# Last projection tile by tile, sample K and V in column groups, first x tile ahead of two constants

## The diff under test

The last projection goes by tiles: in the last head group, blocks 0 to 2 of tiles 0 and 1 and block 3 of tile 0 take the places between the attention tiles, then come the rest and the tiles 2, 3, 8, 4, 5, 6, 7, each with its four blocks in a row. The sums with h1 run one attention tile later than before. h1 is loaded in whole tiles of 1 MB into four places (0 and 1 first, 2 and 3 after the first block 1 is added), where h2 and y are then made. All four weight blocks have buffers of their own. The partial sum of squares is scaled per tile, and the scaling and the store of the last tile go in halves. The K and V of the 32 sample rows are computed as four column groups side by side. At the start, the first x tile is issued ahead of `ident` and `gvec`, a first activation runs ahead of the x tiles, 70 warming matmuls take the place of 100, and the first transposes of the own rows stand ahead of `PKN(0)`.

```diff
+        ht = [A.at(HB0 + 8192 * i, [128, D], F32) for i in range(4)]
...
+        WOB = [wbuf[WN["z", 3] % 2], wz, wq, wbuf[WN["q", 3] % 2]]
+        WOB_FREE = [("zu", 3, 2, 3), ("sz", 3, 2), ("oz", 2, 8), ("qu", 3, 2, 3)]
+
+        OBO = [(0, 0), (1, 0), (0, 1), (1, 1), (2, 0), (2, 1), (3, 0), (3, 1)] + [(blk, s) for s in (2, 3, 8, 4, 5, 6, 7) for blk in range(4)]
...
+        OTILES = (0, 1, 2, 3, 8, 4, 5, 6, 7)
+        PLACE = {s: n % 4 for n, s in enumerate(OTILES)}
...
-                    b = pick("tr", "xtr", ph, slot, half)
+                    b = take(6 + half, "xtr", ph, slot, half) if (ph, slot) == ("m", 0) else pick("tr", "xtr", ph, slot, half)
...
-            for _ in range(100):
+            for _ in range(70):
                 e.matmul(psum[7][:, 0:128], lhsT=ident[:, :], rhs=ident[:, :], start=True, stop=True)
+
+            XU(0)
             for h in range(4):
                 PKN(h)
                 if h == 0:
                     PLG(1, (0,))
-                XU(3 * h)
+                else:
+                    XU(3 * h)
...
-                project(b, hkvT, slot * 128, T, wtile("kv"), 0, 512, "kvp", slot)
+                if T == 32:
+                    quarters(b, hkvT, slot * 128, wtile("kv"), 0, 16).then_inc(*done("kvp", slot))
+                else:
+                    project(b, hkvT, slot * 128, T, wtile("kv"), 0, 512, "kvp", slot)
...
                     if g == 3 and s >= 2:
-                        OB(0, *HS[s - 2])
+                        OB(*OBO[s - 2])
                     if s < 8:
                         SC2(g, s + 1)
                     PV(g, s)
-            OB(0, *HS[7])
-            OB(0, *HS[8])
-            for blk in range(1, 4):
-                for s, T in HS:
-                    OB(blk, s, T)
+            for blk, s in OBO[7:]:
+                OB(blk, s)
...
+            act(rs3[:, 0:1], one1[:, :], AF.Square).then_inc(*done("table"))
...
-                    if g == 3 and s >= 2:
-                        H2A(0, *HS[s - 2])
+                    if g == 3 and s >= 3:
+                        H2A(*OBO[s - 3])
...
+            def Y(s):
+                T = HS[s][1]
                 e.wait_ge(*at("rs3", s))
-                stt(h2[:T, :, s, :], h2[:T, :, s, :], rs3[:T, s:s + 1], gfin[:T, :].rearrange("p (a b) -> p a b", b=512),
-                    ALU.mult, ALU.mult).then_inc(*done("y", s))
...
+                for half in range(2):
+                    c = slice(1024 * half, 1024 * half + 1024)
+                    stt(ht[PLACE[s]][:T, c], ht[PLACE[s]][:T, c], rs3[:T, s:s + 1], gfin[:T, c], ALU.mult, ALU.mult).then_inc(*done("y", s, half))
+
+            for blk, s in OBO[6:]:
+                H2A(blk, s)
+                if (blk, s) == (3, 1):
+                    e.wait_ge(*at("gfin"))
+                    Y(0)
+                if blk == 0:
+                    Y(OTILES[OTILES.index(s) - 1])
+            Y(7)
...
-            e.dma_start(out=ident[:], in_=ident_d).then_inc(*dma("cst", "ident"))
-            e.dma_start(out=gvec[:], in_=gvec_d).then_inc(*dma("cst", "first"))
             for t, rows, T in PLOADS:
+                if t == 1:
+                    e.dma_start(out=ident[:], in_=ident_d).then_inc(*dma("cst", "ident"))
+                    e.dma_start(out=gvec[:], in_=gvec_d).then_inc(*dma("cst", "first"))
                 e.dma_start(out=xf[t][:], in_=rows).then_inc(*dma(XF["p", t], "p", t))
...
+            e.wait_ge(*at("qe", 3, 2, 3))
+            for n, s in enumerate(OTILES):
+                T = HS[s][1]
+                if n == 2:
+                    e.wait_ge(*at("h2", 1, 0))
+                if n >= 4:
+                    e.wait_ge(*at(f"yout{PLACE[s]}", OTILES[n - 4]))
+                e.dma_start(out=ht[PLACE[s]][:T, :], in_=h1s[s * 128:s * 128 + T, :]).then_inc(*dma(f"ht{PLACE[s]}", s))
+                if n == 2:
                     e.dma_start(out=gfin[:], in_=gfin_d).then_inc(*dma("gfin"))
```

More of the change, by code:

```diff
@@ L242, in build_program @@
         RB = A.alloc([128, 1056], F32)
-        junk3 = A.at(H2 - 1024, [128, 512], BF16)
-        assert A.lo <= H2 - 1024
+        assert A.lo <= H2 - 512
         A.setrange(H2 - 512, HB0)
@@ L250, in build_program @@
         Ep, Es, qT, sz = (E0p, E1p), (E0s, E1s), (qT0, qT1), (sz0, sz1)
[L253 to L256, removed]
+        ht = [A.at(HB0 + 8192 * i, [128, D], F32) for i in range(4)]
+        wz = A.at(H2 - 512 + 6656, [128, 16, 512], BF16)
+        wq = A.at(H2 - 512 + 6656 + 16896, [128, 16, 512], BF16)
+        gfin = A.at(R3 + 14592, [128, D], F32)
+        junk3 = A.at(R3 + 14592 + 8192, [128, 512], BF16)
         def slotT(i):
@@ L290, in build_program @@
             WL.append((("q", g), [(w_in_b[:, 512 * g:512 * (g + 1)], 0)], ("qu", g, 2, 3)))
-        for blk in range(4):
-            WL.append((("ob", blk), [(w_out_b[:, 512 * blk:512 * (blk + 1)], 0)], ("ob", blk, 8)))
         WN = {name: n for n, (name, _, _) in enumerate(WL)}
+        WOB = [wbuf[WN["z", 3] % 2], wz, wq, wbuf[WN["q", 3] % 2]]
[3 more added lines that the diff above has]
+        PLACE = {s: n % 4 for n, s in enumerate(OTILES)}
         def wtile(*name):
@@ L751, in PV, with OB @@
                 freed[7] = ("ld", g, s)
-            def OB(blk, s, T):
+            def OB(blk, s):
+                T = HS[s][1]
                 if s == 0:
-                    e.wait_ge(*at(f"w{WN['ob', blk] % 2}", "ob", blk))
+                    e.wait_ge(*at(f"wob{blk}", blk))
                 if blk == 0:
                     e.wait_ge(*at("oz", 3, s))
-                b = pick("ob" if blk else "proj", "ob", blk, s)
+                b = pick("ob" if OBO.index((blk, s)) >= 7 else "proj", "ob", blk, s)
                 if T == 32:
-                    quarters(b, ozT, s * 128, wtile("ob", blk), 0, 16).then_inc(*done("ob", blk, s))
+                    quarters(b, ozT, s * 128, WOB[blk], 0, 16).then_inc(*done("ob", blk, s))
                 else:
-                    project(b, ozT, s * 128, T, wtile("ob", blk), 0, 512, "ob", blk, s)
+                    project(b, ozT, s * 128, T, WOB[blk], 0, 512, "ob", blk, s)
                 freed[b] = ("h2", blk, s)
@@ L1037, in scalar @@
                         e.wait_ge(*at("va", "n", slot - 2))
-                    act(kvf[ki][:T, :], psum[b][:T, :], AF.Copy, scale=rs2[:T, slot:slot + 1]).then_inc(*done("kvfA", slot))
+                    if T == 32:
+                        for j in range(4):
+                            ins = act(kvf[ki][0:32, 128 * j:128 * j + 128], psum[b][32 * j:32 * j + 32, 0:128], AF.Copy, scale=rs2[0:32, slot:slot + 1])
+                        ins.then_inc(*done("kvfA", slot))
+                    else:
+                        act(kvf[ki][:, :], psum[b][:, :], AF.Copy, scale=rs2[:, slot:slot + 1]).then_inc(*done("kvfA", slot))
                 e.wait_ge(*at("kvf" + side(slot), slot))
@@ L1080, in DEN, with SQ3, norm3 @@
                 act(r[:, 0:4 * T], r[:, 0:4 * T], AF.Exp, scale=-1.0).then_inc(*done("rd", g, s))
-            def SQ3(blk, s, T):
+            def SQ3(blk, s):
+                T = HS[s][1]
                 e.wait_ge(*at("h2", blk, s))
-                if blk or s:
-                    e.wait_ge(*at("ss3", *divmod(blk * 9 + s - 1, 9)))
-                act(junk3[:T, :], h2[:T, blk, s, :], AF.Square, accum_out=ss3[:T, s, blk:blk + 1]).then_inc(*done("ss3", blk, s))
+                if (blk, s) != OBO[0]:
+                    e.wait_ge(*at("ss3", *OBO[OBO.index((blk, s)) - 1]))
+                act(junk3[:T, :], ht[PLACE[s]][:T, 512 * blk:512 * (blk + 1)], AF.Square, accum_out=ss3[:T, s, blk:blk + 1]).then_inc(*done("ss3", blk, s))
+            def norm3(s):
+                T = HS[s][1]
+                e.wait_ge(*at("ss3b", s))
+                e.wait_ge(*at("ss3", 3, s))
+                act(rs3[:T, s:s + 1], ss3[:T, s, 3:4], AF.Ln, scale=1.0 / D, bias=ss3b[:T, s:s + 1]).then_inc(*done("rs3l", s))
+                e.wait_ge(*at("rs3l", s))
+                act(rs3[:T, s:s + 1], rs3[:T, s:s + 1], AF.Exp, scale=-0.5).then_inc(*done("rs3", s))
             SILU(0)
@@ L1094, in scalar @@
                     DEN(g, s)
-                    if g == 3 and s >= 2:
-                        SQ3(0, *HS[s - 2])
+                    if g == 3 and s >= 3:
+                        SQ3(*OBO[s - 3])
                     if g < 3 and s == 4:
                         SILU(g + 1)
[L1099 to L1111, removed]
+            for blk, s in OBO[6:]:
+                SQ3(blk, s)
+                if blk == 3:
+                    norm3(s)
         def vector(e):
@@ L1439, in OZ, with H2A @@
                    sz[g % 2][:, :, s * 128:s * 128 + T], ALU.mult).then_inc(*done("oz", g, s))
-            def H2A(blk, s, T):
-                m = blk * 9 + s
+            def H2A(blk, s):
+                T = HS[s][1]
                 b = bank("ob", blk, s)
+                h = ht[PLACE[s]]
                 e.wait_ge(*at("ob", blk, s))
```

(61 more changed lines are left out.)

## The computation

```python
# layer 1: gated linear attention (GLA), 4 heads
xn = rmsnorm(x, g_norm_a); q, k, v, r, glow = split(xn @ w_in_a)
o, S = gla_chunked(q, k, v, log_sigmoid(glow @ w_gate_up + b_gate) / 16, s0)
h1 = x + (rmsnorm(o, g_onorm) * silu(r)) @ w_out_a
# shared K and V, once
k, v = split(rmsnorm(h1, g_norm_kv) @ w_kv)             # 2048 x 512
# layer 2: sliding-window attention, 32 query heads on 4 K/V heads
q, z = split(rmsnorm(h1, g_norm_b) @ w_in_b)
o = sink_attention(q, k, v)                             # window 128, ALiBi, sinks
h2 = h1 + (o * silu(z)) @ w_out_b                       # the last projection, 2048 x 2048
y = rmsnorm(h2, g_final)
```

## Where the time went without the edit

| what | value |
|---|---|
| median of 3 runs | 1285.57 us (1284.95 to 1288.98) |
| profiled execution, time / span of its slowest core | 1285.9 / 1284.4 us |
| TensorE busy / VectorE / ScalarE | 1220.4 / 562.7 / 558.7 us |
| chain that ended last, by engine | PE 88%, DMA 4%, ACT 3%, issue 2%, DVE 1% |
| TensorE busy from 0 to 10, 10 to 62, 62 to 135 us | 0.00, 33.74, 69.43 us |
| TensorE busy from 860 to 1140, 1140 to 1180, 1180 to 1267 us | 278.56, 40.00, 86.67 us |
| TensorE and VectorE busy from 1267 to 1285 us | 0.00 and 8.34 us |

### One profiled run, no edit

The page is one execution under the profiler, slowest core; times in us unless marked ns, Lnnn a source line. Parts: engine busy times, 40 slices in busy tenths (PEclk is TensorE's granted clock), DMA queues, the critical chain, the costliest instruction groups (busy, mean ns, idle before and its releaser), DMA issues.

```text
span 1284.4 us, 23701 instructions; the slowest of 8 cores (1279.7 to 1284.4 us)
## 1 busy us (share of the span) xinstructions
PE 1220.4 (95%) x8606; PEld 658.2 (51%) x8606; DVE 562.7 (44%) x947; ACT 558.7 (43%) x1143; POOL 93.6 (7%) x126
## 2 busy tenths in 40 slices
PE   2899999999999999999999999999999999999994
PEld 1565674554464455445544444456655555554442
DVE  3564442135424622561356455532245454555236
ACT  6565434145416631661453334421137364766222
POOL 0000010001000100010001111100000000000001
PEclk9999999999999999999999999999999999999997
DMA  8978684552855574485539999738644456546978
GB/s 250 192 155 148 130 110 97 66 64 85 132 67 66 142 123 62 85 169 78 64 102 190 188 183 187 140 52 132 82 56 76 58 67 93 66 75 128 152 141 276
DMA packets 110776, 151.90 MB, mean 118 GB/s; under 512 B 5448, under 2 KB 84872, under 8 KB 108440
## 3 DMA queue, kind: packets, MB, share of 16 engines
q0 software_dynamic: 84016, 88.65, 47.6%
q1 hardware_dynamic: 26360, 61.60, 17.7%
q10 hardware_dynamic: 288, 0.14, 0.0%
HBM read 193.58 MB, written 29.10 MB: 173 GB/s over the span
## 4 chain that ended last, share of the span: by engine, by line
PE 88%; DMA 4%; ACT 3%; issue 2%; DVE 1%; DVEq 0%; SPq 0%; POOL 0%; ACTq 0%; POOLq 0%
PE ps L344 28%; PE ps L702 17%; PE ps L520 9%; PE ps L647 7%; PE ps L439 3%; PE ps L407 3%; ACT arena L792 3%; PE ps L737 2%; PE ps L451 2%; DMA sb_wbuf<-w_in_a 2%; DMA arena<-xw 2%; PE ps L357 2%; PE ps L345 2%; PE ps L667 2%; PE ps L715 1%
## 5 line engine op out<-in xcount | busy, mean ns | idle before, releaser
L1116 DVE TENSOR_TENSOR arena<-ps,arena 128x512 f32<-128x512 f32 (+8 forms) x344 | 193.6, 569 | 483.1 <-PE ps L521 151.2
L344 PE MATMUL ps<-sb_wbuf,arena 128*128 128x512 bf16 (+1 forms) x1710 | 388.1, 379 | 0.0
L792 ACT ACTIVATE arena<-arena 128x512 bf16<-128x512 f32 (+9 forms) x363 | 263.8, 750 | 276.7 <-DVE arena L1116 209.2
L792 ACT ACTIVATE arena<-ps 128x512 bf16<-128x512 f32 (+9 forms) x343 | 176.4, 553 | 334.5 <-PE ps L345 105.4
L344 PEld LDWEIGHTS ps<-sb_wbuf,arena 128*128 128x128 bf16 (+1 forms) x1710 | 163.4, 98 | 199.6 <-issue 11.0
L702 PE MATMUL ps<-arena,sb_wbuf 128*128 128x384 bf16 (+1 forms) x1440 | 230.0, 313 | 0.0
L702 PEld LDWEIGHTS ps<-arena,sb_wbuf 128*128 128x128 bf16 x1440 | 138.4, 98 | 83.0 <-issue 12.0
L520 PE MATMUL ps<-arena,sb_wbuf 128*128 128x384 bf16 (+1 forms) x720 | 128.1, 330 | 0.0
L1116 DVE TENSOR_TENSOR arena<-ps,sb_gvec 128x512 bf16<-128x512 bf16 (+4 forms) x142 | 105.0, 777 | 46.8 <-PE ps L358 30.1
L1116 DVE TENSOR_TENSOR arena<-arena 128x1024 bf16<-128x1024 bf16 (+3 forms) x120 | 72.8, 613 | 62.5 <-ACT arena L792 58.5
L647 PE MATMUL ps<-sb_wbuf,arena 128*128 128x512 bf16 x432 | 99.1, 379 | 0.0
(11 more groups left out here) (114 smaller groups left out, 836.4 us busy)
## 6 DMA issues: line engine op xcount, KB each, us to landing
sb_wbuf<-w_in_a POOLq DMA_DIRECT2D x26, 1024.0 KB, 18.4
arena<-xw SPq DMA_DIRECT2D x16, 1024.0 KB, 11.2
sb_wbuf<-w_in_b POOLq DMA_DIRECT2D x16, 1024.0 KB, 15.9
arena<-xw SPq DMA_DIRECT2D x36, 256.0 KB, 8.6
sb_wbuf<-w_in_a POOLq DMA_DIRECT2D x16, 512.0 KB, 21.2
arena<-st_in SPq DMA_DIRECT2D x16, 512.0 KB, 14.2
ssamp<-arena SPq DMA_DIRECT2D x16, 512.0 KB, 3.1
sb_wbuf<-w_out_a POOLq DMA_DIRECT2D x8, 1024.0 KB, 20.7
```

Of the source, the lines that this page charges most:

```text
L344: e.matmul(psum[b][:T, 0:nco], lhsT=xTt[:, k, c0:c0 + T], rhs=wt[:, k, wc:wc + nco], start=k == 0, stop=False)
L792: return e.activation(out=out, in_=in_, func=func, **kw)
L1116: return e.tensor_tensor(out=out, in0=in0, in1=in1, op=op)
```

## Expected

TensorE was taken to set the pace nearly everywhere the change acts. Gains of 2.4 + 6 + 0.9 less 1 for h1 made about 8 us, giving 1277.3 us, range 1273.5 to 1282.

## Timing with the edit

Run time went up by 0.60%.

The changed kernel takes 1292.21 us, median of 5 runs (1291.22 to 1295.21), against 1284.99 us for the kernel before beside it: 1.0060 of its time, with a 95% interval of 1.0049 to 1.0071. It is 7 us slower, where 8 us less was forecast.

What follows compares the result with a forecast made beforehand.

Steps and rivals of the forecast that it cites:

- what h1 costs: Last projection: first whole 1 MB h1 tile lands after 11 to 14 us, sum due after about 10; 1 us taken off.
- The start: Kernel start: moving two issues of 0.39 and 0.41 us shifts the x tile and weights chain by about 0.9 us.
- the banks: Kernel start: the earlier transposes gain little, because their PSUM banks hold up the gate matmuls.
- Sample K and V: K and V of the 32 sample rows: four column groups shorten continuous TensorE work, saving about 2.4 us.
- The end: After the last matmul: about 11.5 us remain in place of a 17.7 us tail, so 6 us go.
- The strongest counter-argument of the prediction: Last projection: first h1 tile lands 6 us later still, stops VectorE then TensorE; with slow last store, 1283 us.

## Review

### Why the prediction was wrong

The main cause of the 7 us: TensorE waits for the weights of block 3 of the last projection (4.0 to 6.7 us on seven cores, 6.2 on the slowest) and then runs for a while at half its clock (1.2 GHz), because 3 MB of h1 and norm weights that nobody needs yet are loaded beside them. With those 3 MB held back until block 3 has landed, and nothing else changed, the kernel took 1283.75 us in place of 1292.21.

- **The step that failed: what h1 costs.** The prediction set whole tiles of h1 against the weights, but asked only whether the first tile comes in time for VectorE, and took off 1 us; a late weight block stood in its sum at nothing. That tile was 0.26 us late on the slowest core (1152.8 us), 0.5 us on one other, and TensorE's wait right behind it was 0.5 us on both: the 1 us covers it. It was the weights that were late: the 3 MB held back took 8.5 us off. The kernel before needs its four weight blocks one after another, about 29 us apart or more: the block loaded from 1139.9 us on landed at 1165.5 and was due at 1180. By tiles, all four are due within 31 us (1143 to 1174); block 3's buffer still comes free only with the last query projection (1142 us), block 2 stands ahead of it in the queue, and block 3 is due at 1174. From 1140 to 1180 us the transfer engines were busy throughout (share 1.05 in the profile, 0.72 before), and the 3 MB added there from 1158 us on pushed block 3 back. Its second half landed 36.5 us after its issue, and 26.9 us after with these 3 MB held back.
- The Trainium skill, page "DMA: Bandwidth & Descriptors", section "Queues, rings and completion order", says that each transfer engine takes turns between the queues that have work for it. The trace agrees: the weights go through GpSimd's queue and h1 through SyncE's, and an earlier issue of the weights (1142 against 1158 us) gave them no precedence.
- **The clock behind the wait.** The granted clock is 0.72 of 2.4 GHz, in the mean, from 1173 to 1185 us on the slowest core, and fourteen matmuls take 5.24 us in place of 3.19. The prediction counted waits alone; here 6.2 us of wait cost about 8. The Trainium skill, page "TensorE: Matmul & The Clock Gate", section "Part 1: The HAM clock gate", says that the low level is the default and activity lifts it; the trace agrees, TensorE having stood idle just before.
- **The start: right in sign, then lost.** The forecast was 0.9 us less. The second head's key projection did begin 1.1 us earlier (65.0 in place of 66.1 us, median of cores). But the transposes moved ahead take the PSUM banks (the places that matmuls write to) of the gate matmuls, TensorE has waits of 0.53, 0.76 and 0.48 us there on the slowest core, and the clock falls to half near 65 us on seven of eight cores (on one before the change), so that the GLA output projection begins 1.2 us later than before (674.4 against 673.2). With the old TensorE order and 100 warming matmuls, and the first x tile still ahead, the kernel took 1288.32 us, 3.9 less, and that projection began at 671.3 us: 1.9 us earlier than before the change, twice the forecast. Whether the moved transposes or the 30 warming matmuls fewer brought the clock down was not tried apart. The prediction saw the banks as a reason for little gain, not for a slower clock.
- **A stall that was not forecast at all.** The sample tile's four blocks now stand in a row, 256 small matmuls, and TensorE stops in their midst for 1.1 to 1.7 us. In a kernel with the 3 MB held back and the old start order, which took 1280.55 us, spreading these blocks between those of the next tile brought 1277.85 us. In a kernel that first uses block 3 some 11 us later, the stall was 1.6 to 4.7 us, with the low clock behind it on seven cores, and spreading the blocks brought 1282.15 us in place of 1288.12.
- **Sample K and V: right mechanism, size too large.** Forecast 2.4 us; on every core 1.57 us went (42.59 to 41.02 us from the start of the last matmul of the GLA output projection to that of the first query projection of layer 2). The small matmuls are so short that the transposes behind them now wait 0.76 us for VectorE's copy of K.
- **The end: right.** Forecast 11.5 us from the last matmul to the end, measured 10.8, where 17.7 were before: 6.9 us gained between the slowest cores, and 4.6 us between the medians of the cores (15.3 to 10.8).

So the gains that were forecast came, with sizes off in both directions, and three costs of the new order ate them. With all three taken away (3 MB held back, the old start, the sample tile spread) the kernel takes 1277.85 us, where 1277.3 had been forecast for the change as it stood. That is in part chance: it is 6.1 us less than the kernel before beside it (1283.98 us), where the gains alone had been put at 9.3. The strongest counter-argument of the prediction, that transfers come late and stop TensorE, named the right resource and the wrong victim: it put the delay on the first h1 tile, through VectorE.

### What to carry to other kernels

When an order of work is changed, list for each transfer when its buffer is free, when it is due and what else runs in that stretch; a transfer that is issued early without need takes from the one that is due next, and one wait on the other's semaphore can be worth more than the whole change. Count a wait of TensorE of several us with the slower matmuls behind it. And do not gather many very short matmuls in one place if full ones can stand between them.

### What the hardware showed that was not expected

TensorE most likely ran out of instructions. The stall among the small matmuls of the sample tile stands behind the same matmul on all eight cores: the 211th of 256 in the three kernels with 70 warming matmuls that keep the blocks in a row, the 181st in the two with 100, so 30 matmuls more at the start bring it 30 matmuls earlier. In all 40 cases (five kernels, eight cores) TensorE went on 1.24 to 1.57 us after a 16 KB transfer on the queue that the profile calls "instruction" had ended, and the stall was longer the later that transfer came: 1.4 us with its end at the stall's begin, 4.7 us with its end 3.3 us after it. On the slowest core of the changed kernel these transfers come 14 to 24 us apart from 1100 us on, but 3.5 us apart in this row. That TensorE waited for exactly these instructions is inferred from this timing; the profile names no releaser. In the kernel before, whose 64 small matmuls stand between full ones, and in the two kernels with the blocks spread, there is no such stall.
